# A two-layer diffusion backbone: the first w_ada third in column halves among the rows of w_in, and the last norm by token

**Profile.** The page is one execution under the profiler, slowest core; times in us unless marked ns, Lnnn a source line. Parts: engine busy times, 40 slices in busy tenths (PEclk is TensorE's granted clock), DMA queues, the critical chain, the costliest instruction groups (busy, mean ns, idle before and its releaser), DMA issues.

```text
span 1401.0 us, 22635 instructions
## 1 busy us (share of the span) xinstructions
PE 1236.7 (88%) x9462; PEld 811.2 (58%) x9462; DVE 305.7 (22%) x852; ACT 187.0 (13%) x454; POOL 58.6 (4%) x95
## 2 busy tenths in 40 slices
PE   5899998988998998987789999898899899898774
PEld 3345586655575766655444568665557576665443
DVE  0125434212211111110020653421211111111003
ACT  1004310100010111010010341010101101001001
POOL 2210004000000000000000000000000000000000
PEclk9899999999999999999879999999999999999986
DMA  9579849899989999999946963789998999999980
GB/s 346 225 294 380 338 160 364 352 422 420 410 334 423 420 421 421 420 420 421 421 152 238 374 243 109 311 351 421 421 410 335 421 421 421 420 420 420 421 363 30
DMA packets 75018, 494.45 MB, mean 353 GB/s; under 512 B 8532, under 2 KB 12904, under 8 KB 19368
## 3 DMA queue, kind: packets, MB, share of 16 engines
q1 hardware_dynamic: 71480, 484.26, 84.7%
q0 software_dynamic: 3440, 8.77, 2.1%
HBM read 490.69 MB, written 2.50 MB: 352 GB/s over the span
## 4 chain that ended last, share of the span: by engine, by line
PE 42%; issue 35%; DMA 16%; DVE 4%; POOL 1%; SPq 1%; ACT 0%; DVEq 0%; POOLq 0%
DMA ring<-in_exp_w_down 9%; PE ps L739 7%; PE ps L1074 7%; DMA ring<-in_exp_w_up 5%; PE ps L1102 5%; PE ps L880 4%; PE ps L1037 4%; PE ps L1121 3%; PE ps L700 3%; DMA ring<-in_w_ada 2%; PE ps L837 2%; PE ps L990 1%; PE ps L859 1%; PE ps L844 1%; PE ps L676 1%
## 5 line engine op out<-in xcount | busy, mean ns | idle before, releaser
L1074 PE MATMUL ps<-ring,kt_buf 128*32 128x256 f32 (+2 forms) x4096 | 330.8, 414 | 80.9 <-DMA ring<-in_exp_w_up 73.1
L1074 PEld LDWEIGHTS ps<-ring,kt_buf 128*32 128x32 f32 (+2 forms) x4096 | 202.2, 127 | 203.9 <-issue 126.2
L1037 PE MATMUL ps<-kt_buf,z 128*128 128x128 f32 x1408 | 178.0, 281 | 1.8 <-DVE kt_buf L1628 1.8
L1102 PE MATMUL ps<-ring,kt_buf 128*32 128x512 f32 (+1 forms) x1024 | 161.3, 623 | 19.1 <-DMA ring<-in_exp_w_down 19.0
L1037 PEld LDWEIGHTS ps<-kt_buf,z 128*128 128x128 f32 x1408 | 167.5, 195 | 16.2 <-issue 14.6
L1121 PE MATMUL ps<-kt_buf 128*128 128x256 f32 x672 | 155.9, 385 | 0.0
L1121 PEld LDWEIGHTS ps<-kt_buf 128*128 128x128 f32 x672 | 124.5, 190 | 48.9 <-issue 21.1
L739 PE MATMUL ps<-ring,ht 128*128 128x456 f32 x256 | 102.6, 565 | 3.9 <-DVE ht L1356 3.9
L1102 PEld LDWEIGHTS ps<-ring,kt_buf 128*32 128x32 f32 (+1 forms) x1024 | 45.8, 121 | 95.3 <-issue 92.1
L1734 DVE SCALAR_TENSOR_TENSOR kt_buf<-kt_buf,ps 128x256 f32<-128x256 f32 x42 | 17.7, 422 | 320.9 <-ACT kt_buf L1287 320.9
L739 PEld LDWEIGHTS ps<-ring,ht 128*128 128x128 f32 x256 | 50.3, 197 | 55.9 <-issue 50.9
(11 more groups left out here) (279 smaller groups left out, 831.4 us busy)
## 6 DMA issues: line engine op xcount, KB each, us to landing
ring<-in_exp_w_gate SPq DMA_DIRECT2D x128, 1024.0 KB, 16.9
ring<-in_exp_w_up SPq DMA_DIRECT2D x128, 1024.0 KB, 19.1
ring<-in_exp_w_down SPq DMA_DIRECT2D x128, 1024.0 KB, 19.4
ring<-in_w_ada SPq DMA_DIRECT2D x12, 3072.0 KB, 13.4
ring<-in_w_ada SPq DMA_DIRECT2D x6, 2048.0 KB, 13.9
ring<-in_w_in SPq DMA_DIRECT2D x6, 1824.0 KB, 16.4
ring<-in_w_out SPq DMA_DIRECT2D x4, 2048.0 KB, 8.5
ring<-in_w_in SPq DMA_DIRECT2D x4, 912.0 KB, 6.8
```

The costliest lines, as they stand in the source:

```text
L1037: last = pe.matmul(ps[:, 4 + b, (c % 4) * P:(c % 4 + 1) * P], h2[:, t, c * P:(c + 1) * P], pick[:, t, :], start=(t == 0), stop=(t == NG - 1))
L1074: last = pe.matmul(ps[w * e:w * (e + 1), b, 0:DE], xg[:, k, w * e:w * (e + 1)], half_of(chunk_of(l, load_of(part, i, e)))[:, k, :], start= ...
L1102: last = pe.matmul(ps[w * e:w * (e + 1), 4 + b, :], sa[:, 256 + k * P + w * e:256 + k * P + w * (e + 1)], down_of(chunk_of(l, load_of("dow ...
```

**Old kernel.**

| | us |
|---|---|
| median of 3 runs | 1402.5 (1399.25 to 1404.74) |
| the profiled execution, own time | 1402.84 |
| its span in the trace | 1401.0 |
| PE busy | 1236.7 (88%) |
| DVE busy | 305.7 (22%) |
| ACT busy | 187.0 (13%) |
| DMA moved | 494.45 MB, mean 353 GB/s |
| mean granted TensorE clock | 0.949 of full |

**Computes.**

```python
def rms_norm(x, g):
    return x * lax.rsqrt(jnp.mean(x * x, axis=-1, keepdims=True) + EPS) * g

def modulation(cvec, w_ada, b_ada):            # w_ada: 1024 x 6144
    m = jax.nn.silu(cvec) @ w_ada + b_ada
    return jnp.split(m[..., None, :], 6, axis=-1)

def layer(x, cvec, p):                         # for the prompt with c_ctx, for the sample with c
    sh1, sc1, g1, sh2, sc2, g2 = modulation(cvec, p['w_ada'], p['b_ada'])
    h = rms_norm(x, p['norm1_g']) * (1 + sc1) + sh1
    qa, ka, va, qb, kb, vb, cq, ckv, kr = split_projection(h @ p['w_in'])     # 1024 x 1824
    o = ...                                    # 16 heads of three kinds of attention
    x = x + g1 * (o @ p['w_out'])
    h2 = rms_norm(x, p['norm2_g']) * (1 + sc2) + sh2
    return x + g2 * moe_ffn(h2, p)             # 64 experts of width 256, top 6, and a shared one

# two layers, then y = rms_norm(x, final_norm_g) for both groups
```

**Modification.**

- The first third of w_ada is loaded and multiplied in two halves. Half h holds columns 512h to 512h+511 of both the shift and the scale, so that it gives the modulation of feature chunks 4h to 4h+3. Each half comes in two parts (k 0 to 5 and 6 to 7) of two transfers each. Rows 0 to 3 of w_in (in chunks of 128) are loaded between the halves.
- The input product takes chunks 0 to 3 of the prompt behind the first half, then the second half of w_ada, then chunks 0 to 3 of the sample, then chunks 4 to 7 of both.
- The first sum of squares is taken by ScalarE from the tokens as they are loaded (a token on each partition), with an accumulating output.
- The two condition vectors are turned by a transpose of their own; most vectors and the small weights are issued by other queues and later. The small loads of layer 0 wait for the second half of w_ada.
- In layer 1 the first norm does chunk 0 ahead of the others.
- The last norm transposes the stream as it is finished, squares it by token on ScalarE with accumulating outputs, multiplies it by a gain row spread over the partitions, and scales it by token. SyncE stores the result in four transfers.

The diff, cut to its core:

```diff
-V_B, V_N1, V_N2, V_QG, V_C, V_F, V_ROWS = 0, 48, 56, 64, 66, 82, 90
+V_C, V_B, V_N1, V_N2, V_QG, V_ROWS = 0, 16, 64, 72, 80, 82
...
-        ada_early = (0, 0)
         ada_late = [[(0, 1), (0, 2), (1, 0)], [(1, 1), (1, 2)]]
-        ada_first = [1, 1 + len(ada_late[0])]
+        ada_first = [0, len(ada_late[0])]
...
+        SPLIT_K = ((0, 6), (6, 8))
+        opening = [("split", 0, 0), ("split", 0, 1), ("in", 0), ("in", 1), ("split", 1, 0), ("split", 1, 1),
+                   ("in", 2), ("in", 3), ("in", 4)]
+        opening_at = {("split", 0, 0): 0, ("split", 0, 1): SLOT, ("in", 0): SLOT + 2048, ("in", 1): 3 * SLOT,
+                      ("split", 1, 0): 2 * SLOT, ("split", 1, 1): 3 * SLOT + 2 * IN_COLS,
+                      ("in", 2): 0, ("in", 3): 2 * IN_COLS, ("in", 4): SLOT}
...
+            for ent in opening:
+                if ent == ("in", 2):
+                    sp.wait_ge(S["half_mm"], 1)
+                if ent == ("in", 4):
+                    sp.wait_ge(S["half_mm"], 2)
+                if ent[0] == "split":
+                    _, h, part = ent
+                    k0, k1 = SPLIT_K[part]
+                    for s in range(2):
+                        o = s * D + h * 512
+                        sp.dma_start(split_of(h, part)[:, :, s, :], I["w_ada"][0, k0 * P:k1 * P, o:o + 512]
+                                     .rearrange("(k p) n -> p k n", p=P)).then_inc(s_open[ent], 16)
+                else:
+                    k0, k1 = WIN_K[ent[1]]
+                    sp.dma_start(rows_of(0, ent[1]), I["w_in"][0][k0 * P:k1 * P, :].rearrange("(k p) n -> p k n", p=P)
+                                 ).then_inc(s_open[ent], 16)
...
+            for h in range(2):
+                sp.wait_ge(S["fin_d"], h + 1)
+                sp.dma_start(y_prompt[0][:, h * 512:(h + 1) * 512], wide[:, 0, h * 512:(h + 1) * 512]).then_inc(s_y, 16)
+                sp.wait_ge(S["fin_a"], h + 1)
+                sp.dma_start(y_sample[0][:, h * 512:(h + 1) * 512], wide[:, 1, h * 512:(h + 1) * 512]).then_inc(s_y, 16)
+            sp.wait_ge(s_out, 16 * 6 * DEPTH)
+            sp.wait_ge(s_y, 16 * 4)
...
+                    pool.wait_ge(S["half_mm"], 4)
                     pool.wait_ge(s_skew0, 16)
                     bias_table(0)
+                    small_loads(0)
...
-            pool.wait_ge(S["fin_c"], 2)
-            pool.dma_start(y_prompt[0], wide[:, 0, :]).then_inc(s_out, 16)
-            pool.dma_start(y_sample[0], wide[:, 1, :]).then_inc(s_out, 16)
...
+            def split_part(h, part):
+                pe.wait_ge(s_open["split", h, part], 32)
+                w = split_of(h, part)
+                for k in range(*SPLIT_K[part]):
+                    for q in range(4):
+                        last = pe.matmul(ps[32 * q:32 * q + 32, 7, h * 256:(h + 1) * 256], csilu[:, k, :],
+                                         w[:, k - SPLIT_K[part][0], q // 2, (q % 2) * 256:(q % 2 + 1) * 256],
+                                         start=(k == 0), stop=(k == KD - 1))
+                last.then_inc(S["half_mm"], 1)
+            def split_turn(h):
+                pe.wait_ge(S["half_c"], h + 1)
+                for j in (2 * h, 2 * h + 1):
+                    last = pe.transpose(ps[:, 6, j * P:(j + 1) * P], ada_sb[:, j * P:(j + 1) * P], ident)
+                last.then_inc(S["half_t"], 1)
+            def in_product(l, i, k, t, n):
+                o = n * NZ
+                return pe.matmul(ps[:, 4 * t + n, 0:NZ], ht[:, k, t * T:(t + 1) * T],
+                                 rows_of(l, i)[:, k - WIN_K[i][0], o:o + NZ], start=(k == 0), stop=(k == KD - 1))
+            pe.wait_ge(S["csilu"], 1)
+            split_part(0, 0)
+            spread(1, 5)
+            split_part(0, 1)
+            split_turn(0)
+            pe.wait_ge(S["ht_d"], 1)
+            for i in range(2):
+                pe.wait_ge(s_open["in", i], 16)
+                for k in range(*WIN_K[i]):
+                    if k == 1:
+                        pe.wait_ge(S["ht_d"], 2)
+                    for n in range(4):
+                        in_product(0, i, k, 0, n)
+            split_part(1, 0)
+            split_part(1, 1)
+            pe.wait_ge(S["hn"], 1)
+            in_product(0, 0, 0, 1, 0)
+            in_product(0, 0, 1, 1, 0)
+            split_turn(1)
+            for n in range(4):
+                if n == 2:
+                    pe.wait_ge(S["half_add"], 2)
+                for i in range(2):
+                    for k in range(*WIN_K[i]):
+                        if n == 0 and i == 0:
+                            continue
+                        last = in_product(0, i, k, 1, n)
+                    if n == 3:
+                        last.then_inc(S["win_mm"], 1)
...
             for i in range(4):
-                sum_squares(2 * DEPTH + 1, i, 5)
-            spread(2 * DEPTH + 1, 5)
-            pe.wait_ge(S["fin"], 1)
-            for t in range(NG):
-                for c in range(KD):
-                    last = pe.transpose(ps[:, 2 * t + c // 4, (c % 4) * P:(c % 4 + 1) * P],
-                                        ht[:, c, t * T:(t + 1) * T], ident)
-                last.then_inc(S["fin_t"], 1)
+                pe.wait_ge(S["x2"], 4 * (DEPTH - 1) + i + 1)
+                for t in range(NG):
+                    for c in (2 * i, 2 * i + 1):
+                        last = pe.transpose(ps[:, 4 + 2 * t + c // 4, (c % 4) * P:(c % 4 + 1) * P],
+                                            xt[:, c, t * T:(t + 1) * T], ident)
+                last.then_inc(S["x2_t"], 1)
...
+            act.wait_ge(s_x, 32)
+            for t in range(NG):
+                act.activation(ht[:].rearrange("p a b -> p (a b)")[:, t * D:(t + 1) * D], wide[:, t, :], ACT.Square,
+                               accum_out=st[:, t:t + 1]).then_inc(S["first_sq"], 1)
...
-            squares(S["x2"], 4 * (DEPTH - 1))
-            act.wait_ge(S["fin_t"], 2)
-            act.activation(wide[:, 1, :].rearrange("p (a b) -> p a b", a=2), ps[:, 2:4, :], ACT.Copy)\
-                .then_inc(S["fin_c"], 1)
+            for h in range(2):
+                act.wait_ge(S["x2_t"], 2 * h + 2)
+                for t in range(NG):
+                    act.activation(ht[:, 4 * h + 2 * t:4 * h + 2 * t + 2, :].rearrange("p a b -> p (a b)"),
+                                   ps[:, 4 + 2 * t + h, :], ACT.Square, accum_out=parts[:, t, h:h + 1])                        .then_inc(S["x2_sq"], 1)
+            act.wait_ge(S["rs"], 2 * DEPTH + 1)
+            for h in range(2):
+                act.wait_ge(S["x2g"], 2 * h + 2)
+                act.activation(wide[:, 1, h * 512:(h + 1) * 512], wide[:, 1, h * 512:(h + 1) * 512], ACT.Copy,
+                               scale=rs[:, 1:2]).then_inc(S["fin_a"], 1)
...
+            def shape(chunks, gs, shift, mod):
+                for c in chunks:
+                    for g in range(NG):
+                        last = dve.tensor_scalar(ht[:, c, g * T:(g + 1) * T], ht[:, c, g * T:(g + 1) * T],
+                                                 gs[:, c, g:g + 1], mod[:, shift + c, g:g + 1], ALU.mult, ALU.add)
+                return last
+            def normed(c0, c1, b):
+                rsb = ps[:, b, 256:512].unsqueeze(1).to_broadcast([P, c1 - c0, NG * T])
+                return dve.tensor_tensor(ht[:, c0:c1, :], xt[:, c0:c1, :], rsb, ALU.mult)
...
+            dve.wait_ge(S["first_sq"], 2)
+            dve.tensor_scalar(ms[:], st[:, 0:NG], 1.0 / D, EPS, ALU.mult, ALU.add).then_inc(S["ms"], 1)
+            dve.wait_ge(S["xt_t"], 1)
+            dve.tensor_copy(xt[:, 0:4, :], xview[:, 0:4, :]).then_inc(S["xt_c"], 1)
+            diagonals(1)
+            dve.wait_ge(S["vec_t"], 1)
+            dve.tensor_copy(colsl[:], ps[:, 4, 0:DEPTH * P].rearrange("p (l r) -> p l r", l=DEPTH)[:, :, 0:V_ROWS])\
+                .then_inc(S["cols_c"], 1)
+            dve.wait_ge(S["rs_mm"], 1)
+            dve.wait_ge(S["xt_c"], 2)
+            normed(0, 4, 5)
+            normed(4, KD, 5).then_inc(S["hn"], 1)
+            def split_modulation(h):
+                dve.wait_ge(S["half_mm"], 2 * h + 2)
+                dve.tensor_copy(ada_sb[:, h * 256:(h + 1) * 256], ps[:, 7, h * 256:(h + 1) * 256]).then_inc(S["half_c"], 1)
+                dve.wait_ge(S["half_t"], h + 1)
+                for s in range(2):
+                    lo = KD * s + 4 * h
+                    last = dve.tensor_tensor(modl[:, 0, lo:lo + 4, :].rearrange("p (q j) g -> p j q g", q=2),
+                                             ps[:, 6, h * 256:(h + 1) * 256].rearrange("p (j q r) -> p j q r", j=2, q=4)
+                                             [:, :, 2 * s:2 * s + 2, 0:NG],
+                                             colsl[:, 0, V_B + lo:V_B + lo + 4].rearrange("p (q j) -> p j q", q=2)
+                                             .unsqueeze(3).to_broadcast([P, 2, 2, NG]), ALU.add)
+                last.then_inc(S["half_add"], 1)
```

(156 more changed lines are left out.)

63 lines of the change are left out of this document (26 added, 37 removed).

**Effect.** Change in run time: -2.3%.

The changed kernel takes 1370.41 us (median of 4 runs, 1369.18 to 1372.61), beside 1403.62 us for the kernel before: a ratio of 0.9769, 95% interval 0.9742 to 0.9797. The span of a trace runs from the first to the last instruction: in the profiled executions it is 1369.3 us (own time 1371.09), 31.7 us less than the 1401.0 before.

What follows compares the result with a forecast made beforehand. The prediction took the opening and the end to lie on the path, TensorE working almost without a gap between them. It summed 1402.5 - 13.5 - 9 - 1 = 1379 us, with a range of 1371 to 1391.

Steps and rivals of the forecast that it cites:

- forecast sum: Whole kernel: 1402.5 less 13.5 (opening), 9 (end) and 1 (layer 1) gives 1379 us.
- the 8 us allowed in the input product: First input product: about 5 us of products for the second w_ada half, plus 3 us for stream waits and clock.
- The stretches lie on the path: Opening and end: both lie on the path, since TensorE works almost without a gap between them.
- The first half of w_ada lands at 17 to 22 us and the product starts near 25: Opening: some 6 MB lands at 291 to 422 GB/s from 2 us; a chain of about 4 us follows.
- The product then holds 49.3 us: First input product: 128 passes of 49.3 us plus allowances, ending near 82 instead of 95.4, 13 to 14 us earlier.
- the 6 MB that must land first: Opening: 4.2 MB first half of the w_ada third, with tokens, table and vectors, some 6 MB before the product.
- The last norm: 9 us less: End: transposes behind the last additions, ScalarE squares, short sum and scaling; stores follow from 1380 or 1381, 9 us less.
- Layer 1, one chunk ahead of the rest: 0.9 us: First norm of layer 1: doing one chunk before the rest is worth 0.9 us.
- The way to end slower: Opening: column halves at half rate, second half past 57 us, low clock; 20 to 30 us more, about 1410; slower 0.04.

**Why the direction of the prediction was right and its size too small.**

The main cause of the measured 33 us is in two places. About half is the opening: the first input product starts at 26.4 instead of 46.1 us and ends 16.3 us earlier, since part of its own rows and no small loads now stand in the stream ahead of the second half of w_ada. The other half, 15.5 us in the traces, is the end: the last norm's chain is 10 us shorter, and the program ends 4.5 instead of 9.8 us after the last store is issued, since SyncE and not GpSimd waits for the stores. With the old end put back the kernel took 1386.04 us, 15.6 more. Against the forecast sum (13.5 for the opening, 9 for the end, 1 for layer 1) the two traces differ by 16.2 up to the last expert product, layer 1 included, by 10.2 from there to the last issue of a store, and by 5.3 from that issue to the end. The steps that failed are the 8 us allowed in the input product for the second half of w_ada, waits and clock (3.8 measured), and above all the time from the last issue to the end, which was left as it was.

- **The stretches lie on the path, and a gain at the opening lasts.** The conclusion was right: the first product with w_out came 16.3 us earlier too, and the last expert product 16.2 us. Its reason, a TensorE that works almost without a gap, was not. In the kernel before, TensorE waits 97 us for expert weights (73.1 for up, 19.0 for down, 5.1 for gate; 93 after), and in the stage of layer 1 the stream moved 400 GB/s (889 to 1345 us). A stage that waits for its loads keeps an earlier start only if its loads start earlier too. They do: SyncE issues them behind products of TensorE and, for most, behind the routing, and the first group of gate loads behind the routing of layer 1 went out 16 us earlier too (the kernel before, then the changed one):

```profile
893.20 4.30 SPq L489 DMA_DIRECT2D ring<-in_exp_w_gate  x4
877.15 4.30 SPq L526 DMA_DIRECT2D ring<-in_exp_w_gate  x4
```

- **The first half of w_ada lands at 17 to 22 us and the product starts near 25.** Right within 1.4 us: its two parts were there for products at 16.4 and by 21.8 us, and the product began at 26.42.
- **The product then holds 49.3 us, 5 us for the second half, and 3 us for waits and clock, and ends near 82.** This was too much. The passes of the product took 48.8 us (14.20, 1.73 and 32.91), the second half and its turn 3.8, and TensorE waited for no load: the stretch was 52.7 us instead of 57.3. With a start 1.4 us later than forecast that gave 16.3 us where 13.5 were forecast. The granted clock was 0.87 and 0.96 of full from 20 to 40 us, where the kernel before had 0.66 and 0.70 from 30 to 50 us. The 49.3 us were measured with that slow spell in them, so an allowance for the clock on top counted it twice.
- **What makes the opening faster.** The forecast credited the halves, and counted the small loads only by leaving them out of the 6 MB that must land first and by finding room for them later. With both halves of w_ada loaded ahead of w_in the kernel took 1379.25 us, 8.8 more; with the small loads at the start it took 1378.5, 8.1 more; with both 1386.68, 16.3 more, and the product then ended at 96.5 us, as late as before the change. So the rows of w_in between the halves carry half of the opening's gain, and the small loads moved behind it the other half. Those loads are 1.8 MB, some 4.6 us of a stream at 400 GB/s; the product started 8.1 us later with them in front, and the rate also fell to 143 GB/s for a few microseconds. That the squares moved to ScalarE gave by itself nothing that the traces show: the sums on TensorE ended at 23.4 us in the kernel before, and the first products with w_ada waited for the transfer until 24.0. The order of the chain behind them did change: before, the reciprocal root, its spread and a norm pass (41.85 to 45.39 us) came after the modulation, and 6.1 us lay between the last product with w_ada and the input product; now they come before it, and it is 3.6 us behind the first half. That saves some 2.5 us, and the 3.8 us of the second half inside the product take more than that back. No run undoes it alone:

```profile
41.85 0.17 DVE ms L1339
...
44.16 1.23 DVE ht L1360
```

- **The last norm: 9 us less.** Right in kind for the chain, and 1.2 us too small: from the last expert product to the end of the last store's issue it was 21.2 us and became 11.0, so 10.2 less. Missed was what follows. The forecast let the end of the program follow the stores at the same distance. It took 9.8 us before and 4.5 after. With the stores still issued by SyncE but the last wait for them on GpSimd, the kernel took 1377.99 us in its one run, and the span ended 9.8 us behind the last issue again. So 5.3 us of the gain come from the engine that waits last, a term that stood in no part of the sum; it is the largest part of the miss. Why GpSimd takes 7.0 to 8.0 us from the last byte to the end, and SyncE 2.2, no trace here shows; that remains open.
- **Layer 1, one chunk ahead of the rest: 0.9 us.** Right where it acts: the norm pass ahead of the first chunk went from 1.23 to 0.43 us, and the lead grew from 16.3 to 17.3 us. It was then given back in a stretch of low clock, so that nothing of this term is left in the result. The same sixteen passes that gather tokens in the routing of layer 1 took 2.78 us before and 3.78 after; the granted clock of the four microseconds around them was 0.72 of full before and 0.50 (1.2 of 2.4 GHz) after. The lead is 16.1 us behind them. Why the clock stood lower there is not shown:

```profile
882.59 2.78 PE L1037 MATMUL ps<-kt_buf,z 128*128 128x128 f32 x16 [0.87 <-DVE kt_buf L1628]
```

```profile
866.13 3.78 PE L1147 MATMUL ps<-kt_buf,z 128*128 128x128 f32 x16 [0.67 <-DVE kt_buf L1779]
```

- **The way to end slower: column halves (rows of 2 KB) at half the rate.** It did not happen. From 10 to 40 us, where the halves and rows of w_in pass, the stream moved 398 to 413 GB/s, against 420 and 422 from 20 to 40 us before, where whole rows of w_ada and w_in pass.

The stores went from GpSimd to SyncE, and the Trainium skill, "DMA: Bandwidth & Descriptors", section Issuing engine by pattern, calls the sync and scalar path generally faster; its Specifications give about 1 us against 0.6 us to the first byte, an estimate of 0.4 us for a store. The traces agree in kind and in about the size. In slices of 0.2 us the first bytes of the stores move some 1.2 us after the start of the first issue in the kernel before and 1.1 us with the four stores on GpSimd, and some 0.85 us in the changed kernel, so about 0.3 us less. Up to the last byte nothing of it is left: with the same four transfers that comes 2.1 us behind the last issue from GpSimd and 2.3 us behind that from SyncE. The 5.3 us of the last wait are another thing than this.

**What to carry to other kernels.**

Where a long product waits for a weight that must first be multiplied itself, load that weight in halves by the chunks of the product's inner dimension, and put rows of the product's own weight between them; and let nothing that is needed only later stand ahead of the first half in any queue, small transfers above all: 1.8 MB of them cost 8.1 us here, more than their 4.6 us of bytes. At the end, read the time from the last issue and from the last byte to the end of the span as terms of their own, and see which engine waits last: here that was worth 5.3 us. Whether a stage that waits for its loads keeps a lead depends on what releases those loads, not on how busy TensorE is.

**What the runs showed of the hardware.**

- The end of the program depends on the engine that waits last for the stores: 2.2 us from last byte to end with SyncE in the changed kernel, and 7.0, 7.5, 7.8 and 8.0 us in the four kernels with the wait on GpSimd, whichever queue the stores were on. Only these two engines were compared.
- With twelve small loads at the start the rate of the whole stream fell from about 400 to 143 GB/s for some microseconds, and without them it did not. The kernel before, which has them at the start too, fell to 9 GB/s in one microsecond, with its DMA engines mostly idle in it. Which load does it, and how, is not shown.
- The weights streamed at 398 to 422 GB/s in the windows named. The Trainium skill, "DMA: Bandwidth & Descriptors", section Where 436 GB/s comes from, holds that about 358 GB/s of HBM, a core's share, binds for such transfers, and sets a measured 425 GB/s beside it. The trace of this kernel, which runs on one core, agrees with the second figure and not with the first, and the measurement decides.
